# An mLSTM / HGRN2 layer on eight cores: order of projections, copies and state loads changed in the second HGRN pass and at the seams around it

### Which function is being tuned?

```python
def mixer_layer(x, conv_buf, C0, n0, m0, S0, lb, ...):
    xn = rmsnorm(x, g_norm)
    proj = xn @ w_in
    xm, zm, om, fh, qh, ih, zh = [proj[..., offs[i]:offs[i + 1]] for i in range(len(SPLITS))]
    # mLSTM group: 4 heads, dk 128, dv 256
    xc, conv_new = causal_conv(xm, conv_buf, conv_w, conv_b)
    xc = jax.nn.silu(xc)
    q, k = xc_h @ w_q, xc_h @ w_k          # by head
    v = xm_h @ w_v
    gates = (concat[q, k, v] @ w_gate + b_gate)
    ig, lf = gates[..., :M_HEADS], jax.nn.log_sigmoid(gates[..., M_HEADS:])
    hm, C1, n1, m1 = mlstm_scan(qf, kf, vf, ig, lf, C0, n0, m0)
    hm = layernorm(hm, m_ln) * jax.nn.sigmoid(om)
    hm = (hm + m_skip * xc) * jax.nn.silu(zm)
    # HGRN2 group: 8 heads, dk = dv = 128
    logf = jnp.log(lbf + (1.0 - lbf) * jax.nn.sigmoid(fl))
    kh = (1.0 - lbf) * jax.nn.sigmoid(-fl)
    qs = jax.nn.silu(qh)
    oh, S1 = hgrn2_scan(heads(qs), heads(kh), heads(ih), heads(logf), S0)
    oh = rmsnorm(oh, h_norm) * jax.nn.silu(zh)
    return x + concat([hm, oh]) @ w_out, conv_new, C1, n1, m1, S1
```

### What does the change do?

- Pass 1 of HGRN: the table of fillers is shifted by one slot, and the first unit of f for a head is projected in the last slot of the head before the one that precedes it. The programs of ScalarE and VectorE follow (the scan's sums, the exponentials, the query activations and the key factors come up to one slot earlier). Of the three copies of x out of PSUM, ScalarE makes two; VectorE made all three.
- The adds of the samples' S updates: for heads 0 to 6 spread over slots 0 to 2, and for the last head ahead of the gate maxima. The convolution's transposes of TensorE and the z and o projections at the stage's end are ordered anew.
- Start of mLSTM in pass 1: QpM is zeroed first; all three loads of C are issued ahead of the small stores of the convolution rows and of m; woA is loaded from slot 5 on; the transposes of the convolution rows come after the q and k projections.
- Output projection of pass 0: the norm of pass 1's tiles is two steps later, and the transposes of the samples' convolution state come after the loop.

In the diff, slot0 (pass 0 of the ScalarE program, same order as before) and lines that only follow the new signal a_xm are cut.

```diff
...
@@ -334,7 +334,7 @@
         FILL = [[["f0"], ["f1"], ["x0"], ["x1"], ["q0"], ["q1"], ["z0", "c0"], ["z1", "c1"]],
-                [["f0", "f1"], ["f2"], ["x0", "x1"], ["x2"], ["q0", "q1"], ["c0", "q2"], ["c1", "z0"], ["z1", "z2", "c2"]]]
+                [["f1", "f2"], ["x0", "x1"], ["x2"], ["q0", "q1"], ["q2", "c0"], ["c1", "z0"], ["c2", "z1"], ["z2", "F0"]]]
...
@@ -602,10 +605,10 @@
                 ringA.use([10])
+                for u in range(nu):
+                    qk(p, 0, u)
...
                     conv_rows()
-                for u in range(nu):
-                    qk(p, 0, u)
...
@@ -631,9 +634,6 @@
                         y_open(p, 5)
-                    elif p == 0 and A == 33:
-                        y_part(p, 0, 0, 1)
-                        y_part(p, 1, 0, 1)
...
@@ -643,8 +643,8 @@
                     if p == 0 and A == 34:
-                        y_part(p, 2, 0, 1)
-                        y_part(p, 3, 0, 1)
+                        for j in range(4):
+                            y_part(p, j, 0, 1)
...
@@ -709,14 +709,14 @@
                     e.wait_ge(*w_landed(p, "x", kc))
-                b = hbank(ringD, ("xm", p, kc, u), v_xm, p, kc, u)
+                b = hbank(ringD, ("xm", p, kc, u), a_xm if p == 1 and u < 2 else v_xm, p, kc, u)
...
                 e.wait_ge(*v_dg.at(p, kc))
-                e.wait_ge(*v_xm.at(p, kc, u))
+                e.wait_ge(*xm_at(p, kc, u))
...
@@ -828,6 +828,8 @@
                     fqz(p, 0, "z", u)
+                if p == 1:
+                    fqz(1, 1, "f", 0)
...
@@ -849,6 +851,9 @@
                                 gate_sums(p, u)
+                            elif kind == "F":
+                                if h < 6:
+                                    fqz(p, h + 2, "f", u)
...
@@ -868,10 +873,13 @@
                 ringD.use([0, 1, 2, 3, 6])
-                for c, w in ((0, "z"), (0, "o"), (1, "z")):
-                    zo(p, 0, c, w)
-                for u in range(nu):
-                    tr_o(p, 7, u)
+                zo(p, 0, 0, "z")
+                zo(p, 0, 0, "o")
+                tr_o(p, 7, 0)
+                if p == 1:
+                    tr_o(p, 7, 1)
+                zo(p, 0, 1, "z")
+                tr_o(p, 7, nu - 1)
...
@@ -880,8 +888,6 @@
                         y_part(p, i, 0, part)
-                if p == 0:
-                    norm(1, 0)
...
@@ -889,10 +895,10 @@
                         n = 8 * hf + i
-                        if p == 0 and n < 14:
-                            norm(1, n - 5)
-                        elif p == 0 and n == 14:
-                            sconv()
+                        if p == 0 and n > 6:
+                            norm(1, n - 7)
+                if p == 0:
+                    sconv()
...
@@ -1024,13 +1030,13 @@
                 nu = len(units(p))
-                if p == 1:
-                    conv_rows()
...
                     qk(p, 0, u)
+                if p == 1:
+                    conv_rows()
...
@@ -1189,10 +1195,93 @@
+            def xm(kc, u):
+                c0, n, _, _ = units(1)[u]
+                e.wait_ge(*p_xm.at(1, kc, u))
+                e.activation(func=AF.Copy, out=XA[:, kc, 4 + c0:4 + c0 + n], in_=banks[ringD.of("xm", 1, kc, u)][:, 0:n]).then_inc(*a_xm.up(1, kc, u))
+            def slot0(h, s):
...
+            def slot1(h, s):
+                if s == 0:
+                    kmt(1, h, 0)
+                    if h > 0:
+                        out_copy(1, h - 1, 2)
+                        s_final(h - 1)
+                        key_halves(1, h, 1)
+                    if h < 7:
+                        forget(1, h + 1, 1)
+                        forget(1, h + 1, 2)
+                elif s == 1:
+                    for u in range(3):
+                        logf(1, h + 1, u)
+                    kmt(1, h, 1)
+                elif s == 2:
+                    xm(h, 0)
+                    xm(h, 1)
+                elif s == 3:
+                    if h > 0:
+                        post(1, h - 1)
+                    out_copy(1, h, 0)
+                    exps(1, h + 1)
+                elif s == 4:
+                    kmt(1, h, 2)
+                    query(1, h + 1, 0)
+                    query(1, h + 1, 1)
+                elif s == 5:
+                    query(1, h + 1, 2)
+                    conv_silu(1, h, 0)
+                elif s == 6:
+                    conv_silu(1, h, 1)
+                    zgate(1, h + 1, 0)
+                    key_halves(1, h + 1, 0)
+                    out_copy(1, h, 1)
+                elif s == 7:
+                    conv_silu(1, h, 2)
+                    zgate(1, h + 1, 1)
+                    hs_state(h, 0)
+                    hs_state(h, 1)
+                    zgate(1, h + 1, 2)
+                    if h < 6:
+                        forget(1, h + 2, 0)
...
                     kmt(p, 7, 1)
+                    xm(7, 0)
+                elif s == 2 and p == 1:
+                    xm(7, 1)
...
@@ -1236,77 +1325,17 @@
                     key_halves(p, 0, part)
+                if p == 1:
+                    forget(1, 1, 0)
...
                             last_head(p, s)
-                        elif s == 0:
-                            kmt(p, h, 0)
-                            if h > 0:
-                                conv_silu(p, h - 1, nu - 1)
-                                out_copy(p, h - 1, nu - 1)
-                                if p == 1:
-                                    s_final(h - 1)
-                                    key_halves(p, h, 1)
-                            if nx:
-                                forget(p, h + 1, 0)
-                        elif s == 1:
-                            if nx:
-                                forget(p, h + 1, 1)
-                            if p == 1:
-                                kmt(p, h, 1)
-                                if nx:
-                                    forget(p, h + 1, 2)
-                            if nx:
-                                for u in range(nu):
-                                    logf(p, h + 1, u)
-                        elif s == 2:
-                            if p == 0:
-                                kmt(p, h, 1)
-                        elif s == 3:
-                            if h > 0:
-                                post(p, h - 1)
-                            if p == 1:
-                                out_copy(p, h, 0)
-                        elif s == 4:
-                            if p == 1:
-                                kmt(p, h, 2)
-                            if nx:
-                                exps(p, h + 1)
-                            if p == 0:
-                                out_copy(p, h, 0)
-                            elif nx:
-                                query(p, h + 1, 0)
-                                query(p, h + 1, 1)
-                        elif s == 5:
-                            if p == 1:
-                                conv_silu(p, h, 0)
-                            if nx:
-                                query(p, h + 1, 2 * p)
-                        elif s == 6:
-                            if nx and p == 0:
-                                query(p, h + 1, 1)
-                            if nx and p == 1:
-                                key_halves(p, h + 1, 0)
-                            if p == 1:
-                                conv_silu(p, h, 1)
-                            if nx:
-                                zgate(p, h + 1, 0)
-                            if p == 1:
-                                out_copy(p, h, 1)
-                        elif s == 7:
-                            if nx and p == 0:
-                                key_halves(p, h + 1, 0)
-                            if p == 0:
-                                conv_silu(p, h, 0)
-                            if nx:
-                                zgate(p, h + 1, 1)
-                            if p == 1:
-                                hs_state(h, 0)
-                                hs_state(h, 1)
-                                if nx:
-                                    zgate(p, h + 1, 2)
+                        elif p == 0:
+                            slot0(h, s)
+                        else:
+                            slot1(h, s)
...
@@ -1319,9 +1348,9 @@
                         n = 8 * hf + i
-                        if p == 0 and 3 <= n < 12:
-                            norm(1, n - 3)
-                            e.wait_ge(*a_norm.at(1, n - 3))
+                        if p == 0 and 5 <= n < 14:
+                            norm(1, n - 5)
+                            e.wait_ge(*a_norm.at(1, n - 5))
...
@@ -1614,6 +1644,8 @@
                     s_k(0)
+                    e.wait_ge(*d_pconv.at())
+                    e.wait_ge(*d_sconvo.at())
...
@@ -1815,47 +1847,41 @@
                     kmod(1, h, 2)
+                    qmod(1, h, 2)
...
```

(122 more changed lines are left out.)

### What did one profiled run look like?

The page is one execution under the profiler, slowest core; times in us unless marked ns, Lnnn a source line. Parts: engine busy times, 40 slices in busy tenths (PEclk is TensorE's granted clock), DMA queues, the critical chain, the costliest instruction groups (busy, mean ns, idle before and its releaser), DMA issues.

```text
span 988.2 us, 21973 instructions; the slowest of 8 cores (971.1 to 988.2 us)
## 1 busy us (share of the span) xinstructions
PE 855.2 (87%) x5358; PEld 474.5 (48%) x5358; DVE 621.9 (63%) x1428; ACT 502.9 (51%) x977; POOL 449.7 (46%) x630
## 2 busy tenths in 40 slices
PE   3889999999889997699989998888956689888996
PEld 2335644544445553354456565555634345454443
DVE  4425477777547875385347777787563478888435
ACT  3445366566456552264466676666534455454042
POOL 5032244444214767120315766676432468687400
PEclk9899799999989999899999999999977789998899
DMA  9365122332152836454163455564425466543934
GB/s 222 59 154 84 22 44 45 51 58 43 23 86 44 139 57 171 149 189 162 21 108 71 108 127 116 129 132 112 110 45 105 119 149 151 160 129 93 211 137 170
DMA packets 78803, 106.32 MB, mean 108 GB/s; under 512 B 4731, under 2 KB 63739, under 8 KB 78558
## 3 DMA queue, kind: packets, MB, share of 16 engines
q0 software_dynamic: 16960, 39.85, 25.3%
q1 hardware_dynamic: 61726, 65.08, 20.8%
HBM read 117.78 MB, written 26.98 MB: 146 GB/s over the span
## 4 chain that ended last, share of the span: by engine, by line
PE 59%; issue 11%; DVE 11%; DMA 6%; ACT 6%; POOL 5%; DVEq 1%; POOLq 0%; ACTq 0%; SPq 0%
PE bank L690 25%; PE bank L671 11%; PE bank L736 5%; DMA s_Cst<-sC 2%; PE bank L787 2%; DMA s_xtH<-x 2%; DVE s_KM L1707 2%; PE bank L475 1%; POOL s_hn L2207 1%; ACT s_Sb L1190 1%; PE bank L722 1%; PE bank L517 1%; POOL s_XA L2219 1%; ACT s_A L1099 1%; PE bank L745 1%
## 5 line engine op out<-in xcount | busy, mean ns | idle before, releaser
L690 PE MATMUL bank<-s_xnT,s_wr 128*128 128x384 bf16 (+1 forms) x1920 | 402.6, 359 | 33.5 <-ACT s_QS L1081 11.5
L690 PEld LDWEIGHTS bank<-s_xnT,s_wr 128*128 128x128 bf16 x1920 | 182.0, 100 | 192.4 <-issue 65.1
L1736 DVE SCALAR_TENSOR_TENSOR s_SG<-s_SG,s_Rt,bank 128x128 f32<-128x128 f32 x128 | 43.7, 341 | 97.6 <-PE bank L768 76.0
L2092 POOL TENSOR_TENSOR s_SQ<-s_Oh 128x384 bf16<-128x384 f32 (+1 forms) x40 | 40.3, 1007 | 92.4 <-ACT s_Oh L1164 67.1
L2073 POOL TENSOR_TENSOR s_QMf<-s_A,s_Rt 128x256 f32<-128x256 f32 x64 | 38.8, 637 | 94.9 <-ACT s_Rt L1112 94.9
L2103 POOL TENSOR_TENSOR s_On<-s_Oh,s_ssh 128x384 bf16<-128x384 f32 (+1 forms) x40 | 44.6, 1124 | 46.9 <-ACT s_ssh L1177 36.8
L1681 DVE TENSOR_TENSOR_SCAN s_AC<-s_msk,s_A 128x384 f32<-128x384 bf16 (+1 forms) x40 | 45.0, 1146 | 30.4 <-ACT s_A L1099 30.4
L2033 POOL DMA_DIRECT2D s_wr<-w_seq x60 | 35.5, 592 | 60.7 <-PE bank L690 47.9
L1326 ACT ACTIVATE s_junk<-s_Y 128x512 bf16<-128x512 f32 x34 | 21.4, 630 | 78.2 <-POOLq L314 48.2
L736 PE MATMUL bank<-s_wr,s_xnT 128*128 128x512 bf16 x272 | 59.0, 379 | 0.0
L1707 DVE SCALAR_TENSOR_TENSOR s_KM<-s_A,s_AC 128x384 bf16<-128x384 f32 (+1 forms) x40 | 43.3, 1110 | 21.9 <-ACT s_AC L1119 21.9
(11 more groups left out here) (269 smaller groups left out, 1876.8 us busy)
## 6 DMA issues: line engine op xcount, KB each, us to landing
s_wr<-w_seq POOLq DMA_DIRECT2D x60, 512.0 KB, 6.6
s_Y<-x SPq DMA_DIRECT2D x17, 512.0 KB, 6.6
y<-s_Y SPq DMA_DIRECT2D x17, 512.0 KB, 2.6
s_Sst<-sS SPq DMA_DIRECT2D x16, 512.0 KB, 5.1
sSo<-s_Sst SPq DMA_DIRECT2D x16, 512.0 KB, 4.3
s_Cst<-sC SPq DMA_DIRECT2D x16, 512.0 KB, 4.4
sCo<-s_Cst SPq DMA_DIRECT2D x16, 512.0 KB, 3.9
s_xtO<-x SPq DMA_DIRECT2D x9, 512.0 KB, 4.8
```

Source lines behind the costliest of these rows:

```text
L690: m = e.matmul(banks[b][:, 0:n], lhsT=wr[:, slot, k, :], rhs=xnT[:, k, c0:c0 + n], start=k == 0, stop=k == 7)
L1736: e.scalar_tensor_tensor(out=SG[:, h, :], in0=SG[:, h, :], scalar=Rt[h % 2][:, i:i + 1], in1=banks[ringU.of("u", p, h, i)][:, 0:128], op0= ...
```

### What were the times without the change?

| | before |
|---|---|
| median of 3 runs (lowest to highest) | 988.21 us (987.29 to 1031.75) |
| profiled execution: its own time | 989.98 us |
| span of its slowest core (core 6); all cores | 988.2 us; 971.1 to 988.2 us |
| granted TensorE clock, mean by core | 0.948 to 0.959 |
| TensorE busy | 855.2 us (87%) |
| VectorE busy | 621.9 us (63%) |
| ScalarE busy | 502.9 us (51%) |
| GpSimd busy | 449.7 us (46%) |
| HBM read and written | 117.78 MB, 26.98 MB |
| chain that ended last | PE 59%, issue 11%, DVE 11%, DMA 6%, ACT 6%, POOL 5% |

### What was predicted before the run?

TensorE was taken to bound the kernel, busy 855.2 of 988.2 us. Savings of 8 (heads), 15 (seam) and 3 (output projection), less 5 given back, made 21 us, so 967 us; range 955 to 980.

### What happened to the run time?

Change in run time: +1.9%.

The changed kernel takes 1006.6 us (median of 4 runs on the chip of the comparison). The ratio of its time to the time before is 1.0188, with a 95% interval of 1.0163 to 1.0212: 1.9% slower; 1006.6 is 18.4 us more than 988.21. The ratio and its interval leave out the executions in which the cores of a die showed a lower clock and took longer, such as one of 1048.04 us of the changed kernel. The forecast was 967 us with a range of 955 to 980.

A forecast was written before the change was run, and what follows sets the result against it.

The forecast's parts named there:

- the saving in the heads: Second pass's HGRN heads: filling f and q one slot earlier cuts TensorE's wait for query activations; 8 us saved after new waits.
- The named way to a slower kernel: HGRN heads and mLSTM: ScalarE's x copies delay key transposes and exponentials, 2 us a head; woA starves states; about 997 us.
- Its second half: mLSTM loop, within the slower case: woA's loads starve the sample states by 12 us, eating the gains at the seams.
- the seam: Last head to first mLSTM slot: adds ahead of gate maxima, QpM first, loads reordered, higher clock; 15 us saved.
- the first output projection: First pass: two tiles of projection ahead of TensorE's 5.9 us wait for the first normed tile cover about 3 us.
- the mLSTM slots: woA loading beside the sample states, plus a later convolution transposes' copy at the first pass's end, costs 5 us.

### Why was the prediction wrong?

**The main cause.** The changed kernel is slower because the fourth add on the samples' HGRN state and the decay that follows it came one slot later, ahead of other work in GpSimd's queue. With that add and decay put back in slot 1, and all else of the change kept, the kernel took 974.68 us (ratio 0.9872 to the time before); with them late it took 1006.6 (ratio 1.0188). The stretch of the heads on core 6 (from the samples' output matmuls of head 0 to those of head 7, seven head lengths) was 196.2 us before, 233.5 after and 203.3 with the add and the decay put back.

**How it reaches TensorE.** VectorE's add stands behind the sums in slot 2; GpSimd idles 6.31 us for it, decays for 2.77 us, and only then norms the last head's output; ScalarE's output copy waits 6.66 us for that norm; and in ScalarE's queue the exponentials, the third key copy and the query activations stand behind the output copy. TensorE then waits 3.64 us a head for the key copy and 0.99 us for the query activations. With the decay behind the norm on GpSimd the heads fell to 216.6 us, not to some 200, because the exponentials also waited up to 2.3 us a head at P16, a small buffer that the late decay was still reading; with a third P16 buffer as well they fell to 201.5 us and the kernel to 974.12 (ratio 0.9847). With only the output copy moved out of the way nothing was gained (1007.23 us): the state's store and load then came too late, and ScalarE waited up to 5.2 us a head for the load.

**The step that failed: the saving in the heads.** Filling f and q one slot earlier was to take most of TensorE's wait for the query activations away and to save 8 us in the heads. The heads took 37.3 us more. The forecast looked only at the place of the fillers, and priced the moved adds only at the stage's end; for heads 0 to 6 it put them at nothing. It didn't ask, for the adds of heads 0 to 6, who waits for the add (the decay), what stands behind the decay in GpSimd's queue (the norm), and what in turn stands behind the reader of that. The trace of before showed that link already (ScalarE's wait from 520 to 700 us, then its first exponential of a head):

```profile
ACT s_Oh L1164 <- POOL s_On L2103: 17.5, 6, 3.0
...
626.73 1.17 ACT L1105 ACTIVATE s_A<-s_AC 128x1152 f32<-128x1152 f32 x1 [0.42 <-DVE s_RA L1699]
```

ScalarE's output copy waited 17.5 us in 6 heads for the norm. It was harmless there: only a key copy stood between it and the exponentials, and these waited another 0.42 us for VectorE, so the output copy wasn't what held them. The change moved the exponentials ahead of the key copy, right behind the same wait, and made the wait 6.66 us. The rest of the step was right in kind and too large. With the stall taken away by the order on GpSimd and the third P16 buffer, TensorE's waits for the query activations were 2.3 us in 6, against 11.5 us in 7 before, and new waits for the x copies took back 4.0 us. From head 0 to head 6 the eight cores then took 165.5 us on average against 168.9, so the new slots were worth about 3 us and not 8. The full stretch of core 6 was still 201.5 us, because in the last head the decay, now behind a norm that comes late there, held the load of the next state, and TensorE stood 7.6 us for it; without that stop an estimate is 193.9 us (201.5 - 7.6) against 196.2.

**The clock added to it.** In the heads the granted clock was 1.00 before and 0.91 after. TensorE fell from the higher of its two levels (2.4 GHz) to the lower (1.2 GHz) in the part of each head after the 3.64 us stop; a projection of 8 matmuls took 2.77 us there instead of 1.47. In the stretch of 233 us it is busy for 193.3 us, where the same work of 196 us before took 175.6: of the 37.3 us, some 18 are slower matmuls and the rest are waits. With the stall gone the clock was 1.00 again up to the last head. The Trainium skill, page "TensorE: Matmul & The Clock Gate", section "Part 1: The HAM clock gate", gives the same two levels and says that the gate follows how busy the array has been; by that rule, the trace agrees (2.77 us against 1.47 for the same group of matmuls).

**The named way to a slower kernel was half right.** It had ScalarE's queue holding up the key transposes and exponentials, which is the path that the trace shows, but blamed the x copies and put 2 us on a head. With all x copies back on VectorE the kernel took 1007.75 us, and with the copies left on ScalarE but add and decay back in slot 1 it took 974.68, so the copies aren't the cause; the queue was held by GpSimd, and each head grew by 5.3 us (37.3 over 7). Its second half, woA's load starving the samples' C states by 12 us, did come (below).

**What was right: the seam.** The forecast took 15 us off the way from the last head to the first mLSTM slot, by the adds ahead of the gate maxima, QpM (the tile that takes the samples' queries) zeroed first and the C loads ahead. Core 6 shows 16.6 us less (49.8 to 33.2), the eight cores 14.8 on average (48.3 to 33.5). TensorE's wait for the adds fell from 9.0 to 3.5 us, and its wait of 8.2 us for QpM at the first slot is gone: GpSimd now waits 1.95 us for the state where it waited 14.31.

**What was too small: the first output projection.** The forecast said 3 us; it gained 10.9 us (79.6 to 68.7). The 5.9 us wait for the first normed tile vanished, and a wait for the mLSTM output at the start of the stage, 8.1 us in 2, fell to 2.0, which the forecast hadn't looked at: the change also puts the second halves of two tiles one slot later. The two effects weren't run apart.

**What was lost in the mLSTM slots.** The forecast gave back 5 us in all, for woA's load beside the stream of C states and the later copy of the samples' convolution rows. Over the eight cores the mLSTM slots of pass 1 took 169.2 us on average before, 176.7 in the changed kernel and 176.9 with the old heads and the same seams, so about 7.5 us were lost. Core 6 alone hides it (6.2 and 2.0 us), since its 174.0 us before were the longest of all cores. The trace of the changed kernel shows the way:

```profile
800.48 1.80 POOL L2194 DMA_DIRECT2D s_woA<-w_out  x2
...
825.15 2.32 POOL L2254 TENSOR_TENSOR s_Cst<-s_Cst,s_DECb 128x256 f32<-128x256 f32 x4 [10.76 <-DMA s_Cst<-sC]
...
831.79 0.37 PE L567 MATMUL bank<-s_identb,s_hn 128*128 128x128 bf16 x2 [6.07 <-POOL s_hn L2231]
```

GpSimd issues woA's load and then stands 10.76 us for a C state; the norm of the hidden state (hn) stands behind that state's decay in its queue, and TensorE waits 6.07 us for the norm. With the old heads this wait was 8.0 us, and before, when woA was loaded ahead of the slots, it was at most 0.3, although GpSimd stood up to 9.16 us for a C state there too, at a place where TensorE didn't wait for a norm. This is the same pattern as in the heads, a late operation ahead of a norm on GpSimd. woA's load wasn't moved by itself, so how much of the 7.5 us is its doing is not shown.

**The sum.** With the old heads and the changed seams the kernel took 973.26 us (ratio 0.9827): the seams are worth 1.7%, close to the 988 - 15 - 3 + 5 = 975 us that the forecast's terms give without the one on the heads. That the sum comes so close is in part luck. On the average of the eight cores the seam gained 14.7 us in that kernel, the output projection 10.6 where 3 were forecast, the mLSTM slots lost 7.7, and some 2 more were lost in stretches that the forecast didn't look at. Only the term on the heads failed in sign: 8 us were to come off and 37.3 came on.

### What carries over to other kernels?

When an operation moves to a later slot, follow its readers through every engine's queue: the cost isn't its own time but whatever stands in order behind the first engine that waits for it, and an old wait that cost nothing becomes costly once critical work is put behind it. A late writer holds others by every buffer that it touches, so expect a second and a third wait to appear when the first is taken away; the remedy is to bring the late operation forward, or to free all of its ways at once, and to look at the first and the last step of the loop by themselves, where the order of the queues is another. Where a stop like the 3.64 us here repeats in each step of a loop, ask what the matmuls after it cost at the lower clock too.

### What did the runs show of the hardware?

Stops of TensorE of 3.64 us and then 0.99 us in each head brought the mean granted clock of the heads from 1.00 to 0.91, and that nearly doubled the loss; stops of 1.6 us in each head before had left it at 1.00. With the decay behind the norm, where up to the last head the longest stop was 1.0 us but several followed one another, it was 0.96:

```profile
517.00:700.00 183.00, 160.25 (x1198) 101.47 (x1196) 127.77 (x298) 117.08 (x222) 100.38 (x138) 0.96 0.46 107
```

In the 40 us that hold woA's load in the changed kernel (795 to 835 us), stores and loads of 512 KB of the C states took 9.5 and 8.2 us (medians) from issue to landing. In a like stretch of the kernel before, without that load (790 to 830 us), they took 5.0 and 4.7 us.

A change of ScalarE's table cost 1.29 us from the start of the load (606.95) to the next activation (608.24), right behind a copy that ended at 606.93. The Trainium skill, page "ScalarE: Activation LUTs", section "What ACT_TABLE_LOAD costs", has about 1283 ns for the load, which the trace confirms with 1.28 us, and a further drain that would make it 2.66 us in all; at this place the trace shows no such time, and the measurement decides.
